# Token tiles of a decoder layer run skewed by four weight units at the start, at one handover and at the end

## The edit

The two token tiles are no longer multiplied unit by unit in three places. In the first four units of each FFN (`front`) TensorE runs all four units for tile 0, then all four for tile 1; in the last four units of W_out and of the last down product (`back`) likewise. The transposes of the first two 512-column chunks of the normed input are made by tile (`first_rows`, `second_rows`), those of the chunks 2 and 3 stand among tile 1's matmuls. Squares, PSUM read-out, norm sum, rsqrt, residual, upper and lower part are made by tile as well, and are placed at other points of the ScalarE and VectorE programs. x is loaded with tile 0's first two chunks ahead, and the output is stored in eight pieces instead of four. Semaphores that are used only once are merged (`once`), which leaves the order of the work as it is. The number of matmuls, transposes and bytes does not change.

```diff
+NORMS = [(R_X, None), (R_MEM, None), (R_D1, None), (R_H1, None), (R_OUT, 0), (R_OUT, 1), (R_H2, None), (R_D2, 0), (R_D2, 1)]
+SKEW = RING
...
-            for c in range(4):
-                sp.wait_ge(sem("h_ready"), 8 + c + 1)
-                sp.dma_start(out_v[:, :, c * CW:(c + 1) * CW], nat[:, :, c * CW:(c + 1) * CW]).then_inc(sem("out_stored"), 16)
-            sp.wait_ge(sem("out_stored"), 4 * 16)
+            for t in range(NT):
+                for c in range(4):
+                    if t == 0:
+                        sp.wait_ge(sem("h_first"), 4 + c + 1)
+                    else:
+                        sp.wait_ge(sem("h_ready"), 8 + c + 1)
+                    sp.dma_start(out_v[:, t, c * CW:(c + 1) * CW], nat[:, t, c * CW:(c + 1) * CW]).then_inc(sem("out_stored"), 16)
...
-            rsqrt(R_OUT)
+            rsqrt(R_OUT, t=0)
+            rsqrt(R_OUT, t=1)
             for c in range(4):
                 store_h(1, c)
             rsqrt(R_H2)
...
-            def chunk(n0, j0, count, hi, lo, par, before, between=None):
-                for j in range(count):
+            def chunk(n0, j0, count, hi, lo, par, before, between=None, skip=0, skew=0):
+                for j in range(skip, count - skew):
                     unit(n0 + j, j0 + j, hi, lo, UK * j, par, j == 0, j == count - 1, before)
                     if between is not None:
                         between(j0 + j)
+            def front(f, q):
+                n0, tq = UB[f"gu{f + 1}"], (T_X, T_H2)[f]
+                if f == 1:
+                    pe.wait_ge(acc_out[0], q)
+                for t in range(NT):
+                    for j in range(SKEW):
+                        if t == 0:
+                            pe.wait_ge(lo_ready, n0 + j + 1)
+                            pe.wait_ge(sem("first_lo"), 4 * f + j + 1)
+                        else:
+                            pe.wait_ge(t_lo, half_tiles(tq) + j + 1)
+                        for k in range(UK):
+                            for m, (x, w) in enumerate(((x_hi, whi), (x_hi, wlo), (x_lo, whi))):
+                                ins = nc.tensor.matmul(acc[:, 0, t, :], x[:, UK * j + k, t * P:(t + 1) * P], w[:, j % RING, k, :],
+                                                       start=j == 0 and k == 0 and m == 0, stop=False)
+                        if t == 1:
+                            ins.then_inc(unit_used, 1)
+                        if t == 0 and j >= 2:
+                            second_rows(f, j - 2)
+                        if t == 1 and j in (1, 3):
+                            norm_chunk(f, 2 + j // 2)
+            def back(n0, j0, count, hi, lo, par, after=None):
+                for t in range(NT):
+                    for j in range(count - SKEW, count):
+                        if t == 0:
+                            pe.wait_ge(lo_ready, n0 + j + 1)
+                        for k in range(UK):
+                            for m, (x, w) in enumerate(((hi, whi), (hi, wlo), (lo, whi))):
+                                ins = nc.tensor.matmul(acc[:, par, t, :], x[:, UK * j + k, t * P:(t + 1) * P],
+                                                       w[:, (j0 + j) % RING, k, :], start=False,
+                                                       stop=j == count - 1 and k == UK - 1 and m == 2)
+                        if t == 1:
+                            ins.then_inc(unit_used, 1)
+                            if after is not None:
+                                after(j - (count - SKEW))
+                    if t == 0:
+                        ins.then_inc(sem("first_half"), 1)
...
-                    if first and j in (0, 2):
-                        norm_chunk(f, 2 + j // 2)
...
+                if first:
+                    front(f, q)
+                    pe.wait_ge(t_lo, half_tiles((T_X, T_H2)[f]) + SKEW + 1)
                 for half in range(2):
-                    chunk(at(base, i, 2 * U_D, half * U_D), half * U_D, U_D, x_hi, x_lo, half, q + i, between)
+                    chunk(at(base, i, 2 * U_D, half * U_D), half * U_D, U_D, x_hi, x_lo, half, q + i, between,
+                          skip=SKEW if first and half == 0 else 0)
...
+            def first_rows(f, c):
+                if f == 0:
+                    pe.wait_ge(sem(f"x_in{c}"), 16)
+                else:
+                    pe.wait_ge(sem("h_first"), c + 1)
+                v = mix[:, 2 * c:2 * c + 2, :].rearrange("p b (k s) -> p (b k) s", s=SEQ)
+                for blk in range(4):
+                    ins = nc.tensor.transpose(v[:, blk, 0:P], nat[:, 0, c * CW + blk * P:c * CW + (blk + 1) * P], ident)
+                ins.then_inc(sem("first_done"), 1)
+            def second_rows(f, c):
+                if f == 0:
+                    pe.wait_ge(sem(f"x_in{4 + c}"), 16)
+                else:
+                    pe.wait_ge(sem("h_ready"), 4 + c + 1)
+                v = mix[:, 2 * c:2 * c + 2, :].rearrange("p b (k s) -> p (b k) s", s=SEQ)
+                for blk in range(4):
+                    ins = nc.tensor.transpose(v[:, blk, P:2 * P], nat[:, 1, c * CW + blk * P:c * CW + (blk + 1) * P], ident)
+                ins.then_inc(t_done, 1)
...
-                        chunk(at(base, i, 2 * U_F, half * U_F), half * U_F, U_F, act_hi, act_lo, half, q + i, between)
+                        last = (f, i, half) == (1, 1, 1)
+                        chunk(at(base, i, 2 * U_F, half * U_F), half * U_F, U_F, act_hi, act_lo, half, q + i, between,
+                              skew=SKEW if last else 0)
+                        if last:
+                            back(at(base, i, 2 * U_F, half * U_F), half * U_F, U_F, act_hi, act_lo, half)
...
-                    chunk(UB["out"] + c * U_D, c * U_D, U_D, x_hi, x_lo, c % 2, QB["out"] // 2 + c // 2, between)
+                    chunk(UB["out"] + c * U_D, c * U_D, U_D, x_hi, x_lo, c % 2, QB["out"] // 2 + c // 2, between,
+                          skew=SKEW if c == 3 else 0)
+                back(UB["out"] + 3 * U_D, 3 * U_D, U_D, x_hi, x_lo, 1, lambda j: first_rows(1, j - 2) if j >= 2 else None)
...
-            norm_chunk(0, 0)
+            first_rows(0, 0)
             pe.wait_ge(sem("vecT_ready"), 1)
-            norm_chunk(0, 1)
-            pe.wait_ge(t_lo, half_tiles(T_X) + 1)
+            first_rows(0, 1)
             gu(0, 0, True)
...
-            norm_chunk(1, 0)
-            norm_chunk(1, 1)
-            pe.wait_ge(t_lo, half_tiles(T_H2) + 1)
...
+            def square_rows(n, b, t):
+                k = (None, R_OUT, R_D2)[b]
+                if t == 0:
+                    ac.wait_ge(sem("first_half"), b)
+                else:
+                    ac.wait_ge(unit_used, n + 1)
+                ac.wait_ge(sem("squared"), 8 * k + 6 + t)
+                act(junk[:, :], acc[:, 1, t, :], ACT.Square, accum_out=ssp[:, k, t, 3:4]).then_inc(sem("squared"), 1)
...
+            def upper_rows(f, c, t):
+                v = mix[:, 2 * c:2 * c + 2, :].rearrange("p b (k s) -> p (b k) s", s=SEQ)
+                rows, gain = slice(t * P, (t + 1) * P), (0, 3 * KT_D)[f] + 4 * c
+                if t == 0:
+                    ac.wait_ge(sem("first_done"), 2 * f + c + 1)
+                else:
+                    ac.wait_ge(t_done, (T_X, T_H2)[f] + c + 1)
+                for half in range(2):
+                    for blk in (2 * half, 2 * half + 1):
+                        ins = act(x_hi[:, 4 * c + blk, rows], v[:, blk, rows], ACT.Copy, scale=vecT[:, gain + blk:gain + blk + 1])
+                    ins.then_inc(sem("first_hi") if t == 0 else t_hi, 1)
...
-                    if first and j in (0, 2):
+                    if first and j in (1, 3):
                         first_upper(f, 2 + j // 2)
...
+                    if j % U_D == U_D - 1 and j < 3 * U_D:
                         c = j // U_D
                         square_product(UB["out"] + j, c % 2, 1, c)
+                    if j == 4 * U_D - SKEW - 1:
+                        square_rows(None, 1, 0)
+                    if j == 4 * U_D - 3:
+                        upper_rows(1, 0, 0)
+                        square_rows(UB["out"] + 4 * U_D - 1, 1, 1)
+                    if j == 4 * U_D - 2:
+                        upper_rows(1, 1, 0)
...
-            for c in range(4):
+            for t in range(NT):
+                for c in range(2):
+                    ac.dma_start(nat[:, t, c * CW:(c + 1) * CW], x_v[:, t, c * CW:(c + 1) * CW]).then_inc(sem(f"x_in{4 * t + c}"), 16)
+            for c in (2, 3):
                 ac.dma_start(nat[:, :, c * CW:(c + 1) * CW], x_v[:, :, c * CW:(c + 1) * CW]).then_inc(sem(f"x_in{c}"), 16)
...
             for s in range(RING):
                 if s % 2 == 0:
-                    first_upper(0, s // 2)
+                    upper_rows(0, s // 2, 0)
                 ac.wait_ge(raw_full[s], LOADED)
                 act(whi[:, s], raw[:, s], ACT.Copy).then_inc(hi_ready, 1)
+            upper_rows(0, 0, 1)
+            upper_rows(0, 1, 1)
```

(149 more changed lines are left out.)

62 lines of the change are left out of this document (30 added, 32 removed).

## What the kernel has to compute

```
h = x + 1/2 * post1(SwiGLU_1(pre1(x)))
u = pre_mix(h);  P = u @ W_in
y_gla = up_gla(GLA(u));  y_gdn = up_gdn(GDN(u));  y_xa = up_xa(XAttn(u, mem))
m = (sig(g1)*y_gla + sig(g2)*y_gdn + sig(g3)*y_xa) @ W_out
h = h + post_mix(m)
h = h + 1/2 * post2(SwiGLU_2(pre2(h)))

def rmsnorm(x, w):
    y = x * lax.rsqrt(jnp.mean(x * x, axis=-1, keepdims=True) + EPS)
    return y * w
def swiglu(x, w_gu, w_down):
    g, u = jnp.split(x @ w_gu, 2, axis=-1)
    return (jax.nn.silu(g) * u) @ w_down
```

## Where the time went without the edit

| what | before |
|---|---|
| median of 3 runs | 2553.8 us (2552.81 to 2554.4) |
| the profiled execution, its time | 2553.03 us |
| its span | 2551.4 us |
| mean granted clock of TensorE | 0.997 |
| TensorE busy | 2524.8 us (99%) |
| VectorE busy | 1364.5 us (53%) |
| ScalarE busy | 1232.1 us (48%) |
| mean DMA rate | 188 GB/s |
| 192 matmuls (16 units) in the chain of waits, second FFN | 43.54 us |
| granted clock from 1800 to 1815 us | 0.77 |
| one split of a unit: ScalarE upper, VectorE lower | 1060 ns, 1228 ns |

### Profiler output for the unedited kernel

One profiled execution on the slowest core, in us unless ns is written; L12 is line 12 of the kernel. 1 busy time (PEld: TensorE's weight loads), 2 busy tenths in 40 slices (PEclk: granted clock), 3 DMA queues, 4 the chain that ended last, 5 costly groups with the idle time before them and its releaser, 6 DMA issues.

```text
span 2551.4 us, 33131 instructions
## 1 busy us (share of the span) xinstructions
PE 2524.8 (99%) x11643; PEld 2096.1 (82%) x11643; DVE 1364.5 (53%) x1493; ACT 1232.1 (48%) x1494; POOL 104.5 (4%) x156
## 2 busy tenths in 40 slices
PE   8999999999999999999999999999999999999998
PEld 7888888888888888888888888888788888888886
DVE  5445454554455457666676464465554544444444
ACT  5444444454445456757575444454544444443442
POOL 4000000000011001101010000000100000000000
PEclk9999999999999999999999999999999999999999
DMA  7666666666667655455454666765666666667654
GB/s 245 189 189 188 190 188 190 190 195 194 193 216 259 195 176 143 149 148 150 138 157 131 207 184 196 229 200 194 192 183 195 191 186 191 185 193 240 191 194 144
DMA packets 286020, 478.89 MB, mean 188 GB/s; under 512 B 17388, under 2 KB 91248, under 8 KB 285168
## 3 DMA queue, kind: packets, MB, share of 16 engines
q1 hardware_dynamic: 279648, 455.16, 59.6%
q0 software_dynamic: 5200, 20.50, 2.3%
q10 hardware_dynamic: 1088, 2.10, 0.3%
HBM read 469.30 MB, written 8.39 MB: 187 GB/s over the span
## 4 chain that ended last, share of the span: by engine, by line
PE 97%; ACT 1%; DMA 1%; DVE 1%; issue 0%; POOL 0%; POOLq 0%; DVEq 0%; ACTq 0%
PE acc L505 91%; PE mix L524 1%; DMA post_a<-n_ffn_post 1%; PE mix L751 1%; PE mix L728 0%; PE mix L718 0%; PE mix L675 0%; DVE nat L1351 0%; PE mix L708 0%; PE mix L609 0%; PE mix L720 0%; PE mix L644 0%; DMA nat<-x 0%; ACT whi L889 0%; PE mix L689 0%
## 5 line engine op out<-in xcount | busy, mean ns | idle before, releaser
L1296 DVE TENSOR_TENSOR wlo<-raw,whi 128x1024 fp32r<-128x1024 f32 x860 | 1054.1, 1228 | 906.1 <-ACT whi L889 902.2
L889 ACT ACTIVATE whi<-raw 128x1024 fp32r<-128x1024 f32 x860 | 910.2, 1060 | 1226.9 <-PE acc L505 1204.2
L505 PE MATMUL acc<-whi,x_hi 128*128 128x512 f32 x1664 | 651.4, 391 | 0.2 <-DVE wlo L1692 0.2
L505 PE MATMUL acc<-whi,x_lo 128*128 128x512 f32 x1664 | 648.4, 390 | 0.0
L505 PE MATMUL acc<-wlo,x_hi 128*128 128x512 f32 x1664 | 648.2, 390 | 0.0
L505 PEld LDWEIGHTS acc<-whi,x_lo 128*128 128x128 f32 x1664 | 312.8, 188 | 65.4
L505 PEld LDWEIGHTS acc<-whi,x_hi 128*128 128x128 f32 x1664 | 313.0, 188 | 64.4 <-issue 0.5
L505 PEld LDWEIGHTS acc<-wlo,x_hi 128*128 128x128 f32 x1664 | 313.0, 188 | 63.9
L505 PE MATMUL acc<-whi,u_hi 128*128 128x512 f32 x896 | 360.2, 402 | 0.0
L505 PE MATMUL acc<-whi,u_lo 128*128 128x512 f32 x896 | 349.6, 390 | 0.0
L505 PE MATMUL acc<-wlo,u_hi 128*128 128x512 f32 x896 | 349.3, 390 | 0.0
(11 more groups left out here) (309 smaller groups left out, 1391.4 us busy)
## 6 DMA issues: line engine op xcount, KB each, us to landing
raw<-w_ffn_gu SPq DMA_DIRECT2D x352, 512.0 KB
raw<-w_ffn_down SPq DMA_DIRECT2D x176, 512.0 KB
raw<-w_in SPq DMA_DIRECT2D x224, 256.0 KB
raw<-w_in SPq DMA_DIRECT2D x96, 512.0 KB
raw<-w_mem_kv SPq DMA_DIRECT2D x32, 512.0 KB
raw<-w_out SPq DMA_DIRECT2D x32, 512.0 KB
raw<-w_in SPq DMA_DIRECT2D x64, 128.0 KB
raw<-w_up_gla SPq DMA_DIRECT2D x16, 512.0 KB
```

The lines of the kernel that those rows point to most:

```text
L505: ins = nc.tensor.matmul(acc[:, par, t, :], x[:, k0 + k, cols], w[:, s, k, :], start=first and k == 0 and m == 0, stop=last and k == UK - ...
L889: act(whi[:, s], raw[:, s], ACT.Copy).then_inc(hi_ready, 1)
L1296: tt(wlo[:, s], raw[:, s], whi[:, s].bitcast(fp32), ALU.subtract).then_inc(lo_ready, 1)
```

## Expected

TensorE was taken as the bound except in three places, where a chain through other engines holds it. Handover 6.0 plus end 2.9 minus start 0.8 gave 8.1 us less: 2545.7 us, range 2541.5 to 2549.5.

## On the chip

Run time stayed within half a per cent, down by 0.34%.

The changed kernel takes 2544.73 us (median of 7 runs, 2543.48 to 2546.12) against 2553.8 us before (7 runs): a ratio of 0.9966, 95% interval 0.9957 to 0.9975, or 9.1 us (0.34%) less. The profiled execution took 2544.56 us, its span is 2542.9 us (2551.4 before).

What follows compares the result with a forecast made beforehand.

Steps and rivals of the forecast that it cites:

- The handover's size: Between W_out and the second FFN: 7.9 us are lost, about 1.9 us remain as small waits, so minus 6.0 us.
- the allowance: At the handover: about 1.9 us left for small waits, as VectorE must fit splits and both tiles' residuals.
- the 7.9 us lost at the handover: Handover before the change: 22.9 us taken for work of 15.0 us at full clock, idle time and slow transposes included.
- The end: Behind the last matmul: four of eight residual pieces move ahead, minus 2.7 us; last store half as large, minus 0.2 us.
- The start: First FFN's first four units: tile 0 needs all four before tile 1; they end at 27.0 instead of 26.2 us, plus 0.8.
- The feared case: Low TensorE clock at the start (plus 4 us) and VectorE starving units at the handover: about 2559 us; slower, chance 0.03.

## Looking back

### Why the prediction was right

**Outcome and main cause.** Forecast were 2545.7 us (2541.5 to 2549.5) and faster; measured were 2544.73 us, 9.1 us less. The main cause is that at the handover from W_out to the second FFN TensorE has work during both norm chains: tile 0's chain runs under tile 1's last W_out matmuls, tile 1's chain under tile 0's first FFN matmuls. The stretch from the first matmul of W_out's last four units to the end of the second FFN's first four fell from 33.76 to 27.11 us. With this part of the change alone, start and end as before, the kernel took 2546.47 us against 2553.2 us, 6.7 us less. With W_out skewed but the second FFN started unit by unit, it took 2551.31 us and the stretch 33.55 us: the first half of the skew brings almost nothing without the second. The second without the first was not run.

**The handover's size (forecast minus 6.0 us, measured minus 6.65).** The step took the work of the stretch (8 units of 2.72 us and 4 transposed chunks of 1.03 us, 25.9 us in all) as the floor, 7.9 us below what the kernel before needed, and allowed 1.9 us of small waits above it. The changed kernel is 27.11 - 25.9 = 1.2 us above that floor: 0.84 us in three waits for VectorE (0.41 us for a residual, 0.27 us for a lower part of the activations, 0.16 us for a weight split), the remainder in no wait that the trace lists. So the direction and the mechanism were right, and the term that was off is the allowance, which had no working behind it and was 0.7 us too large. The floor is itself rough: 1.03 us is the time of eight transposes from the first's start to the last's end, and the next matmul starts 0.79 us behind the first's start (1812.55 to 1813.34 in the changed kernel), so that more than 1.2 us may lie above the pure work. Tile 0's chain, put at about 4.5 us, took 5.1 us (1795.52 to 1800.59), a weight split on VectorE within it, and TensorE waited 0.41 us for its residual.

**The clock.** The prediction counted the slow transposes within the 7.9 us lost at the handover and did not price the clock by itself. Before, the granted clock over 1799 to 1812 us was 0.74 (0.50 while the transposes ran), and each group of eight transposes took 1.97 us; with 20 filler matmuls in the idle time it stayed at 1.00, the group took 1.09 us, and the stretch was 1.28 us shorter. The other 5.4 us are time without useful work: TensorE's waits at the handover were 5.82 us before and 0.84 us after.

**The end (forecast minus 2.9 us, measured minus 3.23).** Half of the residual went ahead of the last matmul: eight pieces of 5.39 us became four of 2.74 us behind it, 2.65 us less. The smaller last store was put at 0.2 us; from the end of the last residual piece to the end of the span it took 3.36 us (2551.4 - 2548.04) before and 3.03 us (2542.9 - 2539.87) after, 0.33 us less. The remaining quarter of a microsecond is a shorter norm chain, with one square and one read-out in place of two: from the last matmul's start to the first residual piece 3.30 us before, 3.05 us after. The sum had left that at nothing. With only the handover changed and the end as before, the whole stretch behind the last matmul's start was 12.09 us again.

**The start (forecast plus 0.8 us, measured plus 0.74).** The step was that tile 0's pass needs all four units before tile 1 can begin, so that the fourth unit's arrival sets the time. In the trace of the changed kernel its product starts at 17.70 us, straight behind its split, with 9.1 us of work behind it, and the fifth unit follows at 26.79 us. With 1 MB of x that is needed only later taken out of the way, the fourth unit was split 1.6 us earlier and the fifth started at 25.84 us. So the mechanism is shown; that the size came out to 0.06 us is in part luck. The forecast kept the split's end of before, 18.14 us, and it was 17.65 us; it counted two groups of transposes behind it where three are, and 9.14 us passed instead of 8.86; and it put the time before at 26.2 us where it was 26.05. The traces scatter by more than that as well: the three kernels with the old start reached the fifth unit at 25.58, 25.85 and 26.05 us, the two with the new start and the same loads at 26.77 and 26.79 us.

By the Trainium skill, page "Trainium Kernel Development and Optimization", section Key Constraints, transfers issued from the queues of SyncE, ScalarE and GpSimd all run on the same 16 DMA engines and interleave. The traces agree: x is issued from ScalarE and the weights from SyncE, the DMA engines were busy throughout (share 1.04 to 1.06 in each 2 us from 8 to 18 us of the changed kernel), and moving only x's loads moved the fourth unit's split.

**What the sum left out.** The stretch between the first FFN's fifth unit and W_out's last four was taken as unchanged and was 0.55 us longer in the changed kernel's trace. That lies ahead of the transposes of the first FFN's residual: from the fifth unit to them it is 745.46 us before and 746.03 us after. There TensorE waits for a residual that waits for a load of the norm gain. In the six kernels traced the stretch spreads over 1761.80 to 1763.09 us, and TensorE's waits for that residual are 0.57 us before, 0.8 us after, 0.98 us with the handover alone and none where the stretch is shortest. The code there is the same in all of them, so the 0.55 us is at least in part scatter; why the load scatters stays open. It took back about as much as the handover's allowance had been too large.

**The feared case.** It had two parts. That VectorE, with splits, residuals and lower parts in one stretch, would starve TensorE at the handover did not come: VectorE was busy 12.87 of 13 us between 1799 and 1812 us, and TensorE waited 0.84 us for it in all, 0.16 us of that for a weight split. There is no room left on VectorE there. That TensorE would stay at its lower clock at the start came in part and cost nothing: in the changed kernel the matmuls from 10.44 to 15.13 us start 0.43 us apart, where 0.23 us is the usual distance (before, those from 12.53 to 14.67 us), but the first three units were done by 16.9 us and the fourth was not split until 17.65.

### What to carry to other kernels

Where a reduction over whole rows separates two matmul phases, splitting the rows into two tiles and running the last units of one phase and the first units of the next tile by tile hides the serial chain twice. Skewing only the end of the first phase is not enough, as nothing then gives TensorE work during tile 1's chain (33.55 us with only the first half, 27.11 us with both, 33.76 us with none; only the second half was not run). Choose the skew from the trace: a tile's pass (here 4 x 1.36 = 5.44 us) has to be about as long as the chain behind it (here 5.1 us). No other skew was tried here, so that is an inference. At the start of a kernel the same skew asks for all its weight units sooner, and costs time when their arrival is the limit (0.74 us here); load what is needed later behind them, which gave back 0.95 us in one trace.

### What the runs showed of the hardware

Loads compete across the queues of different engines. With 1 MB of x issued later from ScalarE's queue, the fourth weight unit from SyncE's queue was split by 16.01 instead of 17.65 us (one trace each).

TensorE's clock fell to the lower level of 1.2 GHz within an idle time of 5.33 us (granted clock 0.50 from 1804.96 to 1809.00 us, eight transposes 1.97 us instead of 1.03), and within one of 4.24 us in the kernel with the second FFN started unit by unit (0.50, four transposes 1.12 us instead of 0.60). Matmuls whose result nobody uses held it at 2.4 GHz: the granted clock of the 13 us stretch was 1.00 instead of 0.74.

At the start of the changed kernel, from 10.44 to 15.13 us, the matmuls start 0.43 us apart instead of 0.23, as they do at a granted clock of 0.50 in the kernel with the second FFN started unit by unit, though the profile's granted clock reads 1.00 there. So at a kernel's start the distance of the matmuls tells more than that column.
